# A mixture-of-experts encoder: the split-weight buffers moved to 0, 64 and 96 bytes past a multiple of 512 in SBUF

### What does this kernel compute?

```python
for i in range(DEPTH):                                   # DEPTH = 2
    h = h + hybrid_mixer(rmsnorm(h, norm_mix_g[i]), ...)  # Fourier / gating / short convolution
    hn = rmsnorm(h, norm_ffn_g[i])
    if i % 2 == 0:
        h = h + (silu(hn @ wg) * (hn @ wu)) @ wd          # dense
    else:                                                 # experts
        top_v, top_i = lax.top_k(hn @ router_w, 2)
        gates = softmax(top_v)
        h = h + sum over e of gate_e * ((silu(hn @ wg[e]) * (hn @ wu[e])) @ wd[e])
return rmsnorm(h, norm_final_g)
```

### What does the change do?

`w_hi` and `w_lo` were two tensors of three slots each; they become six tensors of one slot. Pair 0 stays ahead of `h`. The other two pairs go behind `late_mix`, pair 1 behind the 64 bytes of `cur` and pair 2 behind the further 32 bytes of `one_row`. So pair 0 begins at a multiple of 512 bytes, pair 1 at 64 and pair 2 at 96 bytes past one. The large tensors between lie 32 KB lower than before and still at multiples of 512. The small tables `tab`, `stat`, `topi`, `eps_c`, `steer` come last. No instruction is added or taken away; the operands' addresses change.

```diff
         raw = sb("raw", [P, RAW, SLOT])
-        w_hi = sb("w_hi", [P, SPLIT, SLOT], F32R)
-        w_lo = sb("w_lo", [P, SPLIT, SLOT], F32R)
+        w_hi0 = sb("w_hi0", [P, SLOT], F32R)
+        w_lo0 = sb("w_lo0", [P, SLOT], F32R)
         h = sb("h", [P, NT, D])
...
         late_mix = sb("late_mix", [P, 2, SLOT])
+        cur = sb("cur", [P, 2, TAB])
+        w_hi1 = sb("w_hi1", [P, SLOT], F32R)
+        w_lo1 = sb("w_lo1", [P, SLOT], F32R)
+        one_row = sb("one_row", [P, E])
+        w_hi2 = sb("w_hi2", [P, SLOT], F32R)
+        w_lo2 = sb("w_lo2", [P, SLOT], F32R)
+        w_hi, w_lo = [w_hi0, w_hi1, w_hi2], [w_lo0, w_lo1, w_lo2]
         tab = sb("tab", [P, ITEMS + 2, TAB])
-        cur = sb("cur", [P, 2, TAB])
         stat = sb("stat", [P, 4, 2 * (DEPTH * 2 + 1)])
         topi = sb("topi", [P, NT, E], U32)
-        one_row = sb("one_row", [P, E])
...
         def slot_hi(n):
-            return w_hi[:, n % SPLIT, :]
+            return w_hi[n % SPLIT][:, :]
 
         def slot_lo(n):
-            return w_lo[:, n % SPLIT, :]
+            return w_lo[n % SPLIT][:, :]
```

### Where does the old version spend its time?

One profiled execution on the slowest core, in us unless ns is written; L12 is line 12 of the kernel. 1 busy time (PEld: TensorE's weight loads), 2 busy tenths in 40 slices (PEclk: granted clock), 3 DMA queues, 4 the chain that ended last, 5 costly groups with the idle time before them and its releaser, 6 DMA issues.

```text
span 1384.4 us, 18962 instructions
## 1 busy us (share of the span) xinstructions
PE 1365.0 (99%) x7056; PEld 1162.2 (84%) x7056; DVE 1094.2 (79%) x813; ACT 900.1 (65%) x685; POOL 10.4 (1%) x27
## 2 busy tenths in 40 slices
PE   8999999999999999999999999999999999999996
PEld 7989999979888888888888888888888888888885
DVE  5584444455788888888888888888898888888886
ACT  5354444353567777777777777777777777776774
POOL 1000000000000000000000000000000000000000
PEclk9999999999999999999999999999999999999999
DMA  9846555543989999998999999899989989998940
GB/s 335 278 140 211 184 186 191 188 132 116 371 315 372 375 336 349 370 385 315 371 373 336 350 367 375 322 363 372 380 316 373 373 314 368 373 379 313 376 183 32
DMA packets 195702, 420.68 MB, mean 304 GB/s; under 512 B 6848, under 2 KB 41920, under 8 KB 195664
## 3 DMA queue, kind: packets, MB, share of 16 engines
q1 hardware_dynamic: 194800, 418.01, 84.1%
q0 software_dynamic: 864, 2.15, 0.5%
HBM read 419.09 MB, written 1.05 MB: 303 GB/s over the span
## 4 chain that ended last, share of the span: by engine, by line
PE 97%; DVE 1%; DMA 1%; issue 1%; ACT 0%; DVEq 0%; SPq 0%
PE pU L977 9%; PE pU L979 9%; PE pU L978 9%; PE pG L977 9%; PE pG L979 9%; PE pG L978 9%; PE pY L977 8%; PE pY L979 8%; PE pY L978 8%; PE pS L977 3%; PE pS L978 3%; PE pS L979 3%; PE pS L1231 2%; PE pS L1185 1%; PE pU L1185 1%; DMA raw<-in_w_in_dram 1%
## 5 line engine op out<-in xcount | busy, mean ns | idle before, releaser
L638 DVE TENSOR_TENSOR w_lo<-raw,w_hi 128x2048 fp32r<-128x2048 f32 x201 | 458.1, 2290 | 151.0 <-ACT w_hi L430 151.0
L430 ACT ACTIVATE w_hi<-raw 128x2048 fp32r<-128x2048 f32 x201 | 384.7, 1915 | 146.5 <-PE pY L979 54.8
L638 DVE TENSOR_TENSOR w_lo<-late,w_hi 128x2048 fp32r<-128x2048 f32 x144 | 328.2, 2287 | 35.3 <-ACT w_hi L430 35.3
L430 ACT ACTIVATE w_hi<-late 128x2048 fp32r<-128x2048 f32 x144 | 276.1, 1917 | 73.6 <-PE pY L979 42.0
L977 PE MATMUL pG<-w_hi,xT_hi 128*128 128x512 f32 x448 | 179.2, 400 | 0.0
L977 PE MATMUL pY<-w_hi,hT_hi 128*128 128x512 f32 x448 | 175.1, 391 | 1.9 <-issue 1.5
L979 PE MATMUL pG<-w_hi,xT_lo 128*128 128x512 f32 x448 | 175.2, 391 | 0.0
L978 PE MATMUL pG<-w_lo,xT_hi 128*128 128x512 f32 x448 | 174.6, 390 | 0.0
L979 PE MATMUL pY<-w_hi,hT_lo 128*128 128x512 f32 x448 | 174.4, 389 | 0.0
L978 PE MATMUL pY<-w_lo,hT_hi 128*128 128x512 f32 x448 | 174.4, 389 | 0.0
L977 PE MATMUL pU<-w_hi,xT_hi 128*128 128x512 f32 x448 | 174.3, 389 | 0.0
(11 more groups left out here) (238 smaller groups left out, 1910.4 us busy)
## 6 DMA issues: line engine op xcount, KB each, us to landing
late<-in_moe_w_gate_dram SPq DMA_DIRECT2D x56, 1024.0 KB, 6.9
raw<-in_moe_w_up_dram SPq DMA_DIRECT2D x56, 1024.0 KB, 6.6
raw<-in_moe_w_gate_dram SPq DMA_DIRECT2D x48, 1024.0 KB, 6.6
late<-in_moe_w_down_dram SPq DMA_DIRECT2D x48, 1024.0 KB, 6.4
late<-in_moe_w_up_dram SPq DMA_DIRECT2D x40, 1024.0 KB, 7.4
raw<-in_moe_w_down_dram SPq DMA_DIRECT2D x40, 1024.0 KB, 7.1
late_mix<-in_moe_w_down_dram SPq DMA_DIRECT2D x24, 1024.0 KB, 6.6
raw<-in_w_in_dram SPq DMA_DIRECT2D x16, 1024.0 KB, 7.1
```

The lines of the kernel that those rows point to most:

```text
L430: act.activation(slot_hi(n), slot_raw(n), ACT.Copy).then_inc(hi_ready, 1)
L638: dve.tensor_tensor(slot_lo(n), slot_raw(n), slot_hi(n).bitcast(F32), ALU.subtract).then_inc(lo_ready, 1)
```

### How fast was the old version?

| what | value |
|---|---|
| median of 3 runs | 1387.09 us (1385.82 to 1388.03) |
| the profiled execution | 1386.13 us, span 1384.4 us |
| mean granted TensorE clock | 0.998 of full speed |
| PE matmul busy | 1365.0 us, 99% |
| DVE busy | 1094.2 us, 79% |
| ACT busy | 900.1 us, 65% |
| DMA | 420.68 MB, 303 GB/s from HBM over the span |
| chain that ended last | PE 97%, DVE 1%, DMA 1%, issue 1% |

### What did the forecast say?

The prediction took PE to bound the kernel, its moving reads already at full rate. Its terms summed to 0 us, with up to 3 us of gain or a little loss: 1387 us, range 1383.5 to 1393 us.

### What happened to the run time?

Run time went up by 1.2%.

The changed kernel takes 1403.36 us, the median of 3 runs (1402.35 to 1404.69), against 1387.09 us before: a ratio of 1.0119, 95% interval [1.0096, 1.0142], 16.3 us slower.

A forecast was written before the change was run, and what follows sets the result against it.

The forecast's parts named there:

- What bounds the kernel: Wherever the moved buffers are used, PE bounds: 97% of the chain, busy 99%; only a duration or matmul pitch can move.
- No gain to be had in the expert part: Moving reads already run at full rate with pairs at multiples of 512; no conflict in the steady pitch to remove.
- the slot behind the transposes: Eleven pitches of 0.231 us each, about 0.05 us too much; 56 chunks make 3 us, the bound on any gain.
- The sum of 0 us: Whole kernel: 0 us change, with up to 3 us of gain or a little loss; 0.66 chance of within 0.2%.
- 0.013 us per matmul is fixed: PE's matmuls: beyond one column per cycle at 2.4 GHz, each start-to-start distance holds a fixed 0.013 us.
- The way to the other side: Expert matmuls: pairs at 64 and 96 bytes lose rate, costing 12 us, time 1399 us; chance 0.22 slower by over 0.2%.
- Splits with spare time: DVE's split 2.29 us, ACT's 1.92, against PE's 2.72 per slot; DVE spares about 0.28, hiding changes of a few per cent.

### Why the time rose where no change was forecast

**The main cause.** PE's matmuls with moving weights start further apart when the weights begin at another offset than the stationary operand, tokens or hidden values, that PE loads for the matmuls around them. With the three pairs 96 bytes off, the expert matmuls started 233.4 ns apart and the kernel took 1411.3 us; with the tokens and hidden values moved to 96 bytes as well, 227 ns and 1389.1 us. In this last kernel the mixer's output matmuls, whose stationary operand alone had stayed behind, were still 233.3 ns apart. With all large operands shifted by 32 bytes together it took 1386.7 us. The changed kernel has one pair at 96 bytes (234.0 ns, 9.8 us lost), one at 64 (2.8 us) and one at 0 (3.5 us), together the 16 us that were measured. About two thirds of that is the pairs' own offset: with all three pairs at 96 bytes the pitch, the distance between two starts, is 233.4 ns in place of 226.7, with all three at 64 bytes pair 1's is 229.3 in place of 228.0, which makes an estimate of 9.0 and 1.8 us for one pair each. The other 5 us are left for the change of offset from one slot to the next, which no run isolated. What inside PE makes it so no run shows; that it hangs on how those two operands lie to each other is shown, for 96 bytes. The offset alone does not give the size: at 64 bytes it was 229 ns in the expert part and 233.3 ns in the mixer's output matmuls.

**What bounds the kernel: right.** The prediction held that PE bounds it and that only a matmul's pitch or a duration could move. After the change PE is still 97% of the chain, and the splits take the same 2290 and 1915 ns.

**No gain to be had in the expert part: right.** It held that a steady 226.7 ns had no conflict that new addresses could remove, and that no more than 3 us could come from the slot behind the transposes. No layout that was tried went below 226.7 ns on average there, and all pairs placed anew at multiples of 512 gave 1387.2 us. As a bound on the whole kernel the 3 us did not hold: with all pairs at 64 bytes the parts ahead of the experts took 4.9 us less.

**The sum of 0 us: wrong, and this is the step that failed.** Having found the pitch at full rate before, the prediction carried it over to the new addresses as if it were a property of the matmul. It is one of this layout. The trace held a hint: the slot behind the four transposes ran at 231 ns and came back to 226.7 after about ten matmuls. So a matmul's pitch could be disturbed and had to settle again. The prediction priced that slot as a possible gain of 3 us and did not ask what had unsettled it. In place of the 0 us, the average in the expert part went from 227.2 to 231.3 ns and cost 15.6 us there. After the change pair 0, whose own offset is 0, behaves the same way: its starts are on average 230, 232 and 235 ns apart when PE comes from pair 2, and 227 for the last three matmuls of the slot. That pair 0 pays for the slot ahead of it is read from this pattern; no run isolated it.

**"0.013 us per matmul is fixed": wrong.** The prediction took the 13 ns over one column per cycle as a constant. With all pairs at 64 bytes the 256-column matmuls with stationary weights came 113.3 ns apart in a stretch, 6.6 ns over their 106.7. That layout gained 5 to 6 us ahead of the expert part and lost 8 us in it. In the changed kernel the effect is smaller: its 1488 matmuls of this kind start 118.7 ns apart on average in place of 119.9, an estimated 1.8 us gained, against an estimated 2.4 us lost by the longer 512-column matmuls of the mixer and the dense part. The Trainium skill states, in TensorE: Matmul & The Clock Gate, section "Wait — 56ns, not 53.3ns?", a cost of about 2.5 ns over the column time at the higher clock; the 6.6 ns and the 13 ns here are larger, and the measurement decides for this kernel.

**The way to the other side: the right place, an incomplete mechanism.** It was named as "reads or writes of the pairs at 64 and 96 bytes past the multiple lose rate, so that PE's pitch on them rises", at 231 ns for two thirds of the matmuls, 12 us and 1399 us. The rise is in the pitch, as said. But the pair at 96 bytes is at 234 ns and pair 0 loses too, so the total is 16 us. And being off the multiple costs nothing by itself: 32 bytes more on every operand left the time at 1386.7 us. With a chance of 0.22 for slower and a range that ended at 1393 us, this way was given too little: PE had 97% of the chain, so 2% on its pitch would go to the time in full, and the trace of before could not tell how the pitch would answer to another address.

**Splits with spare time: right.** The forecast that DVE's 0.28 us of room per split would hide a small change there was not even put to the test, as the splits' durations stayed. Its terms were a slot of PE (2.72 us), a split (2.29) and two evictions of 0.68 us for every six splits, and they leave 0.20 us; the 0.28 comes out only with the 0.44 us that the transposes add to PE's time in those six slots. With the splits cut to 16 of 2048 columns, which took DVE's busy time in 900 us from 783 to 156 us, the changed kernel still took 1402.1 us. The ports of ACT and DVE have no part in the loss.

By the Trainium skill (SBUF — State Buffer, section "Who interferes with whom") the moving operand and the weight loads have independent read ports. Here the time depends on how those two lie to each other, 24 us at 96 bytes apart, so in this kernel they are not independent in effect; the measurement decides.

### What carries over to other kernels?

Where PE is the bound and matmuls follow each other without a gap, the steady distance between their starts belongs to the layout and not to the matmul alone. Where the weights move, keep the moving and the stationary operands of the same matmuls at the same offset (here within a multiple of 512 bytes; for stationary weights another offset was the better one in one layout), and when small tensors are placed among large ones, put them where they shift both or neither. Read the distance between starts from the timeline, slot by slot, before and after any change of allocation: PE's busy share is 99% in both kernels and hides a loss of 1.2%.

### What did the runs show of the hardware that was not expected?

- The distance between starts of the expert part's 512-column float32r matmuls is 226.7 ns with moving and stationary operand at the same offset, 229 ns with the moving one 64 bytes off and 233.4 ns at 96 bytes off. In the mixer's output matmuls it is 233.3 ns at 64 bytes as well as at 96. A shift of both operands together, by 32 or by 96 bytes, leaves the 226.7 ns.
- With 256 columns and the weights as the stationary operand an offset of 64 bytes helps: 113.5 ns on average in the dense part in place of 119.9, and 117.6 at 96 bytes. So the best distance depends on which operand is shifted, or on the number of columns; no run separates the two.
- After a disturbance (four transposes, or a slot at another offset) the pitch takes about ten matmuls to come back to 226.7 ns.
- ACT's and DVE's split durations stayed within 2 ns when their operands moved by 64 or 96 bytes, and PE's pitch did not change when four fifths of their work was taken away.
